# Summing expert rows per token: gathers at the end against an adding DMA in each pass

## What was changed

In the loop, the result of a pass is no longer stored by ScalarE. GpSimd issues an indirect DMA that adds its 128 half rows, by index, to a table of token sums in DRAM. The table starts with alpha x plus the biases (written by ScalarE in passes 0 and 1); empty places of a slot are sent to a spare half of the table that holds zeros. GpSimd does this in each pass after issuing the next gather. At the end the four tiles are read back from the table with plain loads, in place of sixteen gathers with their sums. The router stage makes the list of table rows. In the earlier feed-forward stage, fewer zero rows are written to DRAM (2 MB in place of 7.5 MB), and a product waits for the half of the weights that it reads in place of both halves at the start.

```diff
@@ stage_ffn
-            sp.wait_ge(G.y_zeroed, 16 * (-(-(MAX_SLOTS - EXPERTS) * CAP // P)))
+            sp.wait_ge(G.spare_zeroed, 16 * T)
...
-            for r in range(EXPERTS * CAP, MAX_SLOTS * CAP, P):
-                n = min(P, MAX_SLOTS * CAP - r)
-                act.dma_start(G.y_dram[r:r + n, :], zeros[0:n, :]).then_inc(G.y_zeroed, 16)
+            for t in range(T, 2 * T):
+                rows = G.sum_dram[2 * t * P:2 * (t + 1) * P, :].rearrange("(p h) n -> p (h n)", h=2)
+                act.dma_start(rows, zeros[:]).then_inc(G.spare_zeroed, 16)
...
+                if name in ("P1", "P2" if f % 2 else "P3"):
+                    G.W.wait(pe, (("up", "down")[f % 2], g, 0 if name == "P1" else 1))
...
-                landed(f)
@@ stage_route
-            step(nc.vector.scalar_tensor_tensor(out=rowf[:], in0=sl[:], scalar=float(CAP), in1=col[:], op0=ALU.mult,
-                                                op1=ALU.add))
-            nc.vector.tensor_copy(G.choice_row[:], rowf[:])
...
+            nc.vector.tensor_scalar(token_row[:], ps[:, 3, 0:LIST], upper[:, 0:1], None, ALU.add)
+            step(nc.vector.tensor_scalar(empty[:], ps[:, 3, LIST:2 * LIST], 0.0, None, ALU.is_equal))
+            step(nc.vector.tensor_scalar(spare[:], token_row[:], -1.0, tok[:, 0:1], ALU.mult, ALU.add))
+            step(nc.vector.scalar_tensor_tensor(out=spare[:], in0=spare[:], scalar=2.0 * S, in1=empty[:], op0=ALU.add,
+                                                op1=ALU.mult))
+            nc.vector.tensor_tensor(G.slot_rows[:], token_row[:], spare[:], ALU.add)
@@ stage_experts, SyncE
+            sp.wait_ge(q["stored"], 1)
+            for t in range(T):
+                sp.dma_start(G.X[:, t, :], table(t)).then_inc(sums_in[t], 16)
@@ stage_experts, GpSimd
+            def add_rows(i):
+
+                at = slice(i, i + 1) if isinstance(i, int) else bass.ds(i, 1)
+                pool.wait_ge(q["y_ok"], i + 1)
+                nc.gpsimd.tensor_copy(rows[:], G.slot_rows[:, at]).then_inc(rows_ok, 1)
+                pool.wait_ge(rows_ok, i + 1)
+                if not (isinstance(i, int) and i == 0):
+                    pool.wait_ge(held_rows, i)
+                nc.gpsimd.tensor_tensor(row_tick[:], tick[:, 0:1], tick[:, 0:1], ALU.add).then_inc(held_rows, 1)
+                nc.gpsimd.indirect_dma_start(G.sum_dram[:, :], bass.IndirectOffsetOnAxis(rows[:, 0:1], 0), y[:], None,
+                                             compute_op=ALU.add).then_inc(G.y_out, 16)
+
             def body(i, first):
                 pool.wait_ge(q["x_turned"], i + 1)
                 gather(i + 1)
+                if first:
+                    pool.wait_ge(table_in, 16 * T)
+                add_rows(i - 1)
...
-            pool.wait_ge(G.y_out, last * 32 + 32)
+            add_rows(last)
+            pool.wait_ge(G.y_out, last * 16 + 16)
...
-            four(0)
-            choice(G.X[:, end, :], end, 0, sum_in, True)
-            choice(pair, end, 2, pair_in)
-            four(1)
-            pool.wait_ge(sum_in, 16)
-            choice(G.X[:, end, :], end, 1, sum_in, True)
-            pool.wait_ge(pair_in, 16)
-            choice(pair, end, 3, pair_in, True)
-            four(2)
@@ stage_experts, ScalarE
-            def store(i):
-                act.wait_ge(q["y_ok"], i + 1)
-                for h in range(2):
-                    act.dma_start(G.y_dram[bass.ds(i * CAP, CAP), h * HALF:(h + 1) * HALF],
-                                  y[h * CAP:(h + 1) * CAP, :]).then_inc(G.y_out, 16)
+            def to_table(t):
+                act.wait_ge(q["bias_added"], t + 1)
+                act.dma_start(table(t), G.X[:, t, :]).then_inc(table_in, 16)
...
-                if not (isinstance(i, int) and i == 0):
-                    store(i - 1)
                 sigmoid(i)
+                if first:
+                    to_table(2 * i)
                 up_copy(i)
+                if first:
+                    to_table(2 * i + 1)
@@ stage_experts, VectorE
-                    dve.wait_ge(G.y_out, i * 32)
+                    dve.wait_ge(G.y_out, i * 16)
...
-                for k in range(TOP_K if t < T - 1 else 0):
-                    dve.wait_ge(row_in[t * TOP_K + k], 16)
-                    step(nc.vector.tensor_tensor(x, x, plain(t * TOP_K + k), ALU.add))
-                if t == T - 1:
-                    dve.wait_ge(sum_in, 32)
-                    dve.wait_ge(pair_in, 32)
-                    step(nc.vector.tensor_tensor(x, x, pair, ALU.add))
+                dve.wait_ge(sums_in[t], 16)
```

More of the change, by code:

```diff
@@ L1994, in stage_route @@
         col = sb("choice_col", [P, TK])
-        rowf = sb("choice_rowf", [P, TK])
+        token_row = sb("slot_token_row", [P, LIST])
+        spare = sb("slot_spare", [P, LIST])
+        empty = sb("slot_empty", [P, LIST])
         colhot = sb("col_onehot", [P, TK, P])
@@ L2241, in stage_experts, with table @@
         held = sem("ex_held")
[L2242 to L2247, removed]
+        rows, row_tick = sb("slot_rows_now", [P, 1], I32), sb("row_tick", [1, 1])
+        rows_ok, held_rows, table_in = sem("ex_rows_ok"), sem("ex_held_rows"), sem("ex_table_in")
+        sums_in = [sem(f"ex_sums_in{t}") for t in range(T)]
+        def table(t):
+            return G.sum_dram[2 * t * P:2 * (t + 1) * P, :].rearrange("(p h) n -> p (h n)", h=2)
         stats = sb("ln2b_stats", [P, T, 2, 6])
@@ L2416, in _ @@
             last = loop(act, body)
-            store(last)
             nc.scalar.activation(tick[:, 3:4], tick[:, 0:1], ACT.Sqrt).then_inc(q["root_ok"], 1)
@@ L2489, in body @@
                 turn_x(i + 1)
+                if first and not zero:
+                    bias_sum(2)
                 product(xTg, B_G, 0, range(PARTS // 2, PARTS), now, None if zero else i)
+                if first:
+                    bias_sum(0 if zero else 3)
                 if not zero:
                     down(i - 1, before, not first)
-                if first:
-                    bias_sum(0 if zero else 2)
                 turn_gate(i)
@@ L2499, in body @@
                 product(xTu, B_U, 1, range(PARTS), now)
-                if first:
-                    bias_sum(1 if zero else 3)
+                if zero:
+                    bias_sum(1)
             X.turn_bias(pe, ps, 1).then_inc(q["bias_turned"], 1)
@@ L2557, in body @@
                 hidden(i - 1)
+                if first:
+                    add_bias(2)
+                    add_bias(3)
                 result(i - 1, first)
                 dve.wait_ge(q["hT_ok"], i)
-                if first:
-                    add_bias(2)
                 gate(i)
-                if first:
-                    add_bias(3)
             dve.wait_ge(G.h_out, 16 * T)
@@ L2614, in make_shared @@
     G.h_dram = nc.dram_tensor("h_halves", [2 * S, HALF], F32)
-    G.y_dram = nc.dram_tensor("expert_rows", [MAX_SLOTS * CAP, D], F32)
-    G.h_out, G.y_out, G.y_zeroed = sem("h_out"), sem("y_out"), sem("y_zeroed")
+    G.sum_dram = nc.dram_tensor("token_sums", [4 * S, HALF], F32)
+    G.h_out, G.y_out, G.spare_zeroed = sem("h_out"), sem("y_out"), sem("spare_zeroed")
     G.sums_out, G.decays_ok, G.dtf_in = sem("sums_out"), sem("decays_ok"), sem("dtf_in")
@@ L2684, in build @@
         G.gates = sbc(ctx, "choice_gates", [P, T, TOP_K])
-        G.choice_row = sbc(ctx, "choice_row", [P, T * TOP_K], I32)
+        G.slot_rows = sbc(ctx, "slot_rows", [P, LIST], I32)
         G.slot_tokens = sbc(ctx, "slot_tokens", [P, LIST], I32)
```

## The computation

```python
def expert_block(args):
    xb, e = args
    gt = jnp.minimum(xb @ w_gate[e] + b_gate[e], SWIGLU_LIMIT)
    up = jnp.clip(xb @ w_up[e] + b_up[e], -SWIGLU_LIMIT, SWIGLU_LIMIT)
    hid = gt * jax.nn.sigmoid(SWIGLU_ALPHA * gt) * (up + 1.0)
    return hid @ w_down[e] + b_down[e]

y_rows = lax.map(expert_block, (x_rows, block_e)).reshape(n_rows, D)
out = jnp.zeros((T + 1, D), x.dtype).at[row_tok].add(y_rows * row_gate[:, None])[:T]
...
x = layer_norm_2(DEEPNORM_ALPHA_2 * x + out, ln2_g, ln2_b)
```

## The kernel as it stood

| What | Value |
|---|---|
| Time, median of three runs | 2445.36 us |
| Time of the profiled execution | 2447.75 us |
| Span of the profiled execution | 2446.0 us |
| TensorE busy, share of the span | 93% |
| Expert loop: 1337 to 2395 us, TensorE busy in it | 1033.74 of 1058 us |
| DMA rate in the page's slices 25 to 38 of 40 (411 in most) | 393 to 411 GB/s |
| Gather of token rows, median from issue to landing | 6.7 us |
| Load of 512 KB to X from in_x, median to landing | 5.6 us |
| VectorE on the last tile behind its last sum | 2438.66 to 2442.97 us |
| TensorE's wait for feed-forward weights (first groups of products) | 4.9 us |

### Profiler output for the unedited kernel

The page is one execution under the profiler, slowest core; times in us unless marked ns, Lnnn a source line. Parts: engine busy times, 40 slices in busy tenths (PEclk is TensorE's granted clock), DMA queues, the critical chain, the costliest instruction groups (busy, mean ns, idle before and its releaser), DMA issues. The chain is left out here.

```text
span 2446.0 us, 27487 instructions
## 1 busy us (share of the span) xinstructions
PE 2269.4 (93%) x9835; PEld 1082.2 (44%) x9836; DVE 808.7 (33%) x1548; ACT 653.5 (27%) x854; POOL 200.1 (8%) x239
## 2 busy tenths in 40 slices
PE   6998999989899999989896999999999999999991
PEld 4444656634557567544445333333333333333330
DVE  1411555653444454522434212112111121111225
ACT  1211222221010000002301444444444444344440
POOL 1003111100000000001200000000000000000003
PEclk8999999989899999999896999999999999999995
DMA  8354233210722311140007869999999999999995
GB/s 330 135 190 106 78 87 104 94 53 0 279 78 77 130 69 69 52 159 35 1 26 296 341 252 393 411 411 411 411 411 411 407 402 411 408 403 411 411 404 178
DMA packets 189014, 570.75 MB, mean 233 GB/s; under 512 B 12279, under 2 KB 47276, under 8 KB 186892
## 3 DMA queue, kind: packets, MB, share of 16 engines
q1 hardware_dynamic: 172736, 527.89, 55.9%
q0 software_dynamic: 6432, 21.66, 2.5%
q10 hardware_dynamic: 9772, 20.25, 2.2%
HBM read 545.57 MB, written 24.18 MB: 233 GB/s over the span
## 5 line engine op out<-in xcount | busy, mean ns | idle before, releaser
L2398 ACT COPY expert_ring<-expert_ring 128x2048 f32 x180 | 333.1, 1896 | 98.8 <-DMA expert_ring<-in_w_gate_dram 87.4
L2465 PE MATMUL banks<-expert_ring,slot_xT_gate 128*64 128x512 f32 x1440 | 331.8, 603 | 1.4 <-issue 0.7
L2465 PE MATMUL banks<-expert_ring,slot_xT_up 128*64 128x512 f32 x1440 | 320.2, 596 | 4.0 <-DMA expert_ring<-in_w_up_dram 4.0
L2465 PE MATMUL banks<-expert_ring,hiddenT 128*64 128x512 f32 x1440 | 318.4, 595 | 2.1 <-DVE hiddenT L2540 2.1
L2465 PEld LDWEIGHTS banks<-expert_ring,hiddenT 128*64 128x64 f32 x1440 | 103.4, 138 | 208.9 <-issue 206.6
L2465 PEld LDWEIGHTS banks<-expert_ring,slot_xT_gate 128*64 128x64 f32 x1440 | 100.7, 139 | 193.7 <-issue 191.7
L2465 PEld LDWEIGHTS banks<-expert_ring,slot_xT_up 128*64 128x64 f32 x1440 | 98.9, 137 | 193.2 <-issue 182.8
L2548 DVE TENSOR_SCALAR slot_y<-banks,slot_gates 128x512 f32<-128x512 f32 x45 | 33.8, 751 | 412.8 <-PE banks L2465 412.8
L486 PE MATMUL banks<-hT,weight_ring 128*128 128x512 f32 x320 | 142.6, 605 | 2.3 <-PEq L2635 2.3
L2533 DVE TENSOR_TENSOR up_act_T<-banks,expert_bias_T 128x512 f32<-128x512 f32 x45 | 31.1, 692 | 295.4 <-PE banks L2427 295.4
L1354 PE MATMUL banks<-hT,weight_ring 128*128 128x256 f32 x512 | 115.3, 385 | 5.8 <-DMA weight_ring<-in_w_ff_in_dram 4.9
(11 more groups left out here) (440 smaller groups left out, 2469.8 us busy)
## 6 DMA issues: line engine op xcount, KB each, us to landing
expert_ring<-in_w_gate_dram SPq DMA_DIRECT2D x128, 1024.0 KB, 15.5
expert_ring<-in_w_up_dram SPq DMA_DIRECT2D x128, 1024.0 KB, 15.8
expert_ring<-in_w_down_dram SPq DMA_DIRECT2D x128, 1024.0 KB, 12.4
weight_ring<-in_w_ada_dram SPq DMA_DIRECT2D x12, 2048.0 KB, 11.1
weight_ring<-in_w_in_dram SPq DMA_DIRECT2D x8, 2048.0 KB, 14.6
weight_ring<-in_w_ff_in_dram SPq DMA_DIRECT2D x8, 2048.0 KB, 11.0
weight_ring<-in_w_ff_out_dram SPq DMA_DIRECT2D x8, 2048.0 KB, 12.9
weight_ring<-in_w_in_dram SPq DMA_DIRECT2D x24, 512.0 KB, 6.5
```

The lines of the kernel that those rows point to most:

```text
L2398: nc.scalar.copy(flat_ring[:, c * size:(c + 1) * size], flat_ring[:, bass.ds(source + c * size, size)])\
L2465: x = nc.tensor.matmul(ps[h * CAP:(h + 1) * CAP, bank, :], lhs[:, k % 4, (k // 4) * CAP:(k // 4 + 1) * CAP], X.ring[:, m, k, h * HALF:(h + ...
```

## Forecast, written ahead of the run

In the late loop TensorE's passes and the weight stream on the DMA engines were taken as balanced, so added DMA time is paid almost in full. Sum: 2445 + 25 (loop) - 18 (end) - 1 (feed-forward waits) = 2451 us, range 2424 to 2484.

## Timing with the edit

Slower: a run takes 0.92% more time than it did.

The kernel after the change takes 2468.05 us (median of four runs, 2467.64 to 2469.45), against 2444.48 us before in the same comparison: a ratio of 1.0092, 95% interval 1.0078 to 1.0107. It is slower by about 23.6 us. The profiled spans are 2466.3 and 2446.0 us, only 20.3 us apart, because the profiled execution of the kernel before was 3.3 us above its median (2447.75 against 2444.48).

What follows compares the result with a forecast made beforehand.

Steps and rivals of the forecast that it cites:

- That adding costs DMA time: Expert loop: an add takes 0.6 us more DMA time than a store in each of 45 passes, 26 us, some 10 absorbed.
- That the gather comes late: Expert loop: GpSimd issues the add before the next gather, which comes 0.3 us or more late per pass, 12 us in all.
- The loop's term: Expert loop: dearer adds and late gathers together, put at +25 us.
- The end: Behind the loop: add about 7 us, first table read 5.6, four tiles of 4.3, ending near 2425; 18 us back.
- The feed-forward waits: Earlier feed-forward stage: its waits give back 1 us at most.
- The other side: Rival: an add costs DMA no more than a store, gather in time, only the end changes: 2427 us; no own chance given.

## Afterwards

### Why the prediction was right on the direction, and where it was short

The prediction had the kernel slower, at 2451 us in a range of 2424 to 2484 that reaches to either side of no change, with a chance of 0.47 for slower; it measured 2468.05. The direction was right, and so were the two costs that it named in the loop. The size was short by 17 us, because the loop has a third cost, a stall in its first pass, that the prediction did not have.

Main cause of the slowdown: an adding DMA costs more than the store that it replaces, in a loop whose DMA engines have no time to spare, and the 41 us that the loop grows by are more than the 21.4 us that the end gains. With plain indexed writes in place of the adds (the sums per token are left out), and nothing else changed, the kernel took 2437.62 us, 30.4 us less. The second cause is nearly as large: GpSimd issues a gather only behind the add, and the first add waits for the table. With every gather ahead of the add, and the adds left as they are, the kernel took 2442.88 us, 25.2 us less; with only the third gather issued ahead of the wait for the table it took 2448.70 us, 19.4 us less: some 15 of these are the stall in the first pass, and what made the later passes 5.7 us shorter there stays open. With both the plain writes and every gather ahead it took 2424.69 us, 43.4 us less. The 30.4 and the 25.2 overlap by some 12 us: they are in the passes behind the first, where a gather that stands behind an add is late and one that stands behind a plain write is not.

**That adding costs DMA time.** The step was: 0.6 us more for an add than for a store, 26 us in 45 passes, 10 of it absorbed, so 16 us. The mechanism is right. With gathers in time, adds against plain writes differ by 0.73 us of DMA time for each add, 32 us in all, and 16 us of that reached the loop (18.2 us of the kernel's time). That the 16 came out to the microsecond is luck: both the price and the share absorbed were set too low (26 and 10, where 32 and 16 were measured), and the 10 was taken from no row. The price came from a stretch of the kernel before in which one gather that adds into SBUF ran beside plain ones, a near case and not the same transfer. The Trainium skill, page "DMA: Bandwidth & Descriptors", section "Rules for kernel authors", says that an accumulating DMA reads its destination and writes it later. The traces fit that: the row traffic took 8.8% of the engines with adds and 5.7% with plain writes, at 4.46 MB in both, and 1872 packets in place of 1360; no row shows the read by itself.

**That the gather comes late.** The step was: GpSimd issues the gather only behind the add, so it lands at about the moment it is wanted, 0.3 us late or more in each pass, 12 us in all. Right for the passes behind the first: most of them took 22.7 to 23.1 us in place of 22.51, and with all gathers ahead of the adds the 43 steps behind the first were 9.8 us shorter.

**What the step left out.** The loop's term was 25 us (its two parts, 16 and 12, add up to 28; why it is 25 is not said) and came out at 41.0. Behind the first step the loop grew by 29 us, about what the two parts say: 16 for adding, 9.8 for the late gathers, and 3.2 that stay with plain writes and early gathers. What neither part holds is the first pass. The table has to hold alpha x before anything is added, and ScalarE's fourth store of it is issued at 1384.1 us and lands 6.7 us later; GpSimd waits for it in front of the third gather, and TensorE stood still for 12.79 us. Behind it the granted clock of TensorE was 0.50, and the next 16 products took 6.11 us in place of 3.65, so the stall cost about 15 us. The step from the first result to the second took 38.65 us, only 11.95 more than before, because two bias products of 1.98 us had moved out of it. The diff shows that wait, and the trace of before shows where in ScalarE's order the stores would fall, so it could have been counted. The stall also thins the weight stream: from 1440 to 1480 us the DMA engines were busy for 0.62 of the time, against 0.91 before. With plain writes and the same order there was a stall of 11.3 us, a share of 0.67 in that stretch, and yet the 43 steps behind the first took no longer (993.0 us) than with every gather ahead and a share of 0.89 (995.0). So without adds the gap cost nothing later; whether it does with adds was not measured apart.

**The end.** The step was: an add of 7 us, a first read of 5.6, four tiles of 4.3, 18 us back. The end gave 21.4 us. The add took 4.8 us from issue to landing, behind the loop, against 8.3 (median) in all; the first read took 3.5. Both are shorter than the 7 and 5.6 that the estimate took. That the weight queue was done by then is the likely reason; it was not tested.

**The feed-forward waits.** At most 1 us was expected. The wait of 4.9 us for the first weights is gone from TensorE's waits, and a new one of 3.3 us on TensorE's own sequencer stands in its place; GpSimd's first gather of the loop starts at 1335.36 us in place of 1337.93, 2.6 us earlier. That is no gain that can be relied on: in the five kernels that share the new feed-forward stage the loop's first gate product starts anywhere from 1333.8 to 1339.2 us, against 1337.80 before. Up to the first scaling it is gone (1376.48 against 1375.72), since the two bias products that were moved now stand in front of it.

**The other side.** The rival was that an add costs no more than a store and the gather is still in time, 2427 us. The kernel with plain writes and every gather ahead of them comes nearest to that case, and took 2424.69 us; the condition is what fails, not the price.

### What to carry to other kernels

Moving work out of the end and into a loop is free only where the loop has time for it on the resource that moves with it. Here the weight queue held 96.7% of the DMA engines in the late loop and no weights move behind it, and an accumulating DMA took 0.73 us more of the engines than a plain indexed write. Before an in-order engine gets a second job, look at what its new wait stands in front of, in the first pass as well as in the steady ones: issuing the gather ahead of the wait, with the add a pass later, brought back all that the change had lost (0.9991 of the time before, 0.9981 to 1.0001), though no gain that this interval bears out.

### What was not expected of the hardware

TensorE's stall of 12.8 us in the first pass, where it waits for the third gather, costs more than its length. The granted clock of the kernel after, in short stretches around it (us, busy time and instructions of each engine, then the clock, DMA share, GB/s):

```profile
1399.00:1403.00 4.00, 2.16 (x8) 1.22 (x10) 0.00 (x0) 0.00 (x0) 0.00 (x0) 0.50 0.30 121
1403.00:1408.00 5.00, 5.00 (x17) 1.40 (x16) 0.00 (x0) 0.00 (x0) 0.00 (x0) 0.61 0.01 3
1408.00:1415.00 7.00, 7.00 (x34) 2.18 (x31) 0.00 (x0) 6.59 (x6) 0.00 (x0) 1.00 0.59 204
```

Behind the stall TensorE comes back at 0.50, the lower of its two levels (1.2 GHz), and the 16 gate products there take 6.11 us in place of 3.65. Much shorter waits can end so too: behind one of 1.80 us at 2381.9 us the clock was 0.72 over the next 6 us and the same 16 products took 5.35 us, while behind one of 2.42 us at 2213.7 us they took 3.65. So the price of a short wait is not its length alone; what parts the two cases is not shown. The Trainium skill, page "TensorE: Matmul & The Clock Gate", section "What's actually happening", has the two levels; the rows of this kernel show the lower one right behind the long stall.

An add also costs GpSimd more to issue than a plain indexed write: 1.84 against 1.25 us (medians of 45 each), and 8.3 against 6.5 us to land.
